# A two-layer-pair transformer in one launch: scores on halves of the array, and a gate/up input without rstd

## The chip, the cores and the metric

The kernel runs on one core of a Trainium2 chip. TensorE multiplies (PE in the rows; PEld is its weight load), VectorE is DVE, ScalarE is ACT, GpSimd is POOL, and SyncE (SP) only issues transfers. The metric is the device time of one launch in microseconds, the median over several runs; lower is better.

## The reference

A sequence of S = 256 tokens of width 1024 passes through four layers, all in fp32. Each layer is a mixer and a feed-forward part, so there are eight parts, s = 0 to 7; even ones are mixers. Every part works on a normalised input and adds a normalised, gated result:

```python
shift, scale, gate = split(c @ mod_w + mod_b, 3)          # s < 4 only
h = rms_norm(x, norm_w[0]) * (1 + scale) + shift          # s >= 4: rms_norm(x) * g
y = mixer(h)  or  (silu(h @ w_gate) * (h @ w_up)) @ w_down   # 1024 -> 2816 -> 1024
x = x + gate * rms_norm(y, norm_w[1])
```

The mixers: s = 0 holds three compressed, selected and windowed attentions of 8 heads (with sinks for one), s = 2 a blockwise attention and a "stick-breaking" one of 8 heads, s = 4 and 6 are "hybrids": dilated attention of 8 heads of 64 with rotary embedding of q and k, beside a gated linear attention of 4 heads. Every attention score is a dot product over 64 elements.

## The kernel before

**Layout.** Activations lie transposed: X, the part's input h and its result Y are [128, 8, 256], feature chunk by token. A weight tile is [128, 2048] in fp32, read through a ring of four buffers (`raw`). Products are made exact enough by splitting each operand into a high part in a rounded format and a low rest: ScalarE writes the high part (`split_high`, L997), VectorE the difference (`split_low`, L1428, shown as L1415), into rings of three buffers (`SPL = 3`). `mm3` (L546) then makes three passes for each block of 128 x 128 weights: high x high, high x low, low x high (L547, L548, L549). A feed-forward part has 22 gate/up tiles ("GU", each gate and up of 128 features, 2 x 8 x 3 = 48 passes of 256 columns) and 16 down tiles, two for each of 8 output chunks.

**Order.** Each engine runs its own program written out by hand, and semaphores join them. `next_tile` on ScalarE and VectorE splits the weights two tiles ahead of the one that is being used (`AHEAD = 3`); the split of tile k waits until the products of tile k - 3 are done. `background` on VectorE lets one half of a side tile (the modulation vectors' products, L1445) run between tiles, until all 40 side tiles are used up early in part 3.

**A part's start.** `residual` (VectorE) makes Y * gate * rstd and adds it to X, chunk by chunk. ScalarE squares each new chunk of X into one of two buffers (`SQ`), TensorE sums the squares over partitions with a matmul by ones (`stat_add`), ScalarE makes rstd with Ln and Exp (`rstd`, L1025 and L1027). Then `make_h`: VectorE writes Y = X * A * rstd, ScalarE HH = round(Y + shift), VectorE HL = Y + shift - HH, and TensorE may begin with a chunk when its HL is there. rstd, RS, is a row per token, equal on all partitions.

**Gate and up.** Gate and up of a tile go to the two halves of one bank of PSUM, six banks in turn. For tile j ScalarE reads gate with Silu (L1087), VectorE multiplies by up (L1602); the high and low parts of the product are made one tile later (`a_high`, `a_low`).

**Scores.** A step of `attend` handles two heads. Their queries lie on partitions 0 to 63 and 64 to 127 of one chunk. The key chunk is written twice by `apart` (L1008), each copy with one half of the partitions multiplied by zero, so that one matmul with the queries as weights and both copies side by side (2 x 256 or 2 x 128 columns, L720) gives both heads' scores in one bank; two banks (4 and 5) alternate. For the hybrids the key is first rotated: `roped` on VectorE, then `later` on ScalarE waits for it and calls `apart`. VectorE reads the scores with the bias and the row minimum (L1644), ScalarE takes Exp (L1121), TensorE transposes (L728), and one of them copies the transposed block (L1658 or L1129, shown as L1006). Between the steps all three engines run pieces of the mixer's remaining projections (`weave`). An fp32 matmul that isn't split by hand shows as two passes in the profile.

```python
def apart(dst, src):
    q.wait_ge(s_con, 16)
    copy(dst[:, 0, :], src, scale=halves[:, 0:1])
    return copy(dst[:, 1, :], src, scale=halves[:, 1:2])
```

## Time and profile before

| | |
|---|---|
| median of 3 runs | 1541.6 us (1538.35 to 1541.94) |
| profiled execution | 1542.1 us, its span 1540.4 us |
| TensorE busy (share of the span) | 1371.5 us (89%) |
| VectorE busy | 918.9 us (60%) |
| ScalarE busy | 663.9 us (43%) |
| mean granted TensorE clock | 0.937 of full |

The span runs from the first instruction to the last end; the run's time has 1.7 us around it. TensorE's busy share is high because passes are pipelined: one of 0.28 us starts every 0.12. So read the times between starts, and the "idle before" of the first pass after a pause. The granted clock is shown as a share of 2.4 GHz; 0.5 is 1.2 GHz. All buffers are called "t" in the rows, all banks of PSUM "bank".

### The profile page before, as it was taken

Reading aid. Unit: us, or ns where it says so; the run is one execution under the profiler, and the core shown is the slowest. Engines: PE = TensorE matmul, PEld = TensorE weight load, DVE = VectorE, ACT = ScalarE, POOL = GpSimd, SP = SyncE. Lnnn points to the kernel's source line nnn. Section 1 sums busy time; section 2 is a strip of 40 time slices with the busy share of each in tenths; the row PEclk is TensorE's granted clock in tenths of the full one; section 3 lists DMA queues with packets and bytes.
Section 4 is the critical chain, followed back from the end, with each engine's and each line's share of the span. In section 5 each row is a group of like instructions: output and inputs, shape, how many; then the busy total and the mean of one; then the engine's idle time right before and its main releaser. Section 6 shows DMA issues by size and latency. Waiting matters only on the chain.

```text
span 1540.4 us, 24353 instructions
## 1 busy us (share of the span) xinstructions
PE 1371.5 (89%) x10356; PEld 1296.1 (84%) x10356; DVE 918.9 (60%) x1493; ACT 663.9 (43%) x1084; POOL 23.1 (2%) x48
## 2 busy tenths in 40 slices
PE   2889789999988788999988978999998888899996
PEld 1778579999877788999978867999997877799996
DVE  5577867775566567554555466555456655655544
ACT  1444344444454535444344454544434444544442
POOL 0000000000000000000000000000000000000000
PEclk9899889999989999999989888999998988899998
DMA  9736427766536443544533223444453322355451
GB/s 387 271 123 249 164 107 268 279 241 225 205 128 251 154 165 137 187 166 149 201 124 136 83 83 110 163 173 160 169 204 110 122 81 82 110 182 176 147 178 57
DMA packets 41192, 258.20 MB, mean 168 GB/s; under 512 B 4587, under 2 KB 6795, under 8 KB 16508
## 3 DMA queue, kind: packets, MB, share of 16 engines
q1 hardware_dynamic: 34320, 211.53, 38.3%
q0 software_dynamic: 5856, 42.21, 7.3%
q10 hardware_dynamic: 908, 2.91, 0.5%
q8 instruction: 82, 1.34, 0.3%
q14 instruction: 26, 0.21, 0.0%
HBM read 255.29 MB, written 1.08 MB: 166 GB/s over the span
## 4 chain that ended last, share of the span: by engine, by line
PE 76%; DVE 12%; ACT 7%; issue 3%; DMA 2%; SPq 0%; DVEq 0%; ACTq 0%
PE bank L547 22%; PE bank L548 22%; PE bank L549 22%; PE bank L552 7%; DVE t L1415 5%; ACT t L997 3%; DVE t L1445 2%; DMA t<-wall 2%; DVE t L1418 2%; ACT t L1006 1%; DVE t L1644 1%; PE bank L720 1%; ACT t L1121 1%; PE bank L698 1%; DVE t L1658 1%
## 5 line engine op out<-in xcount | busy, mean ns | idle before, releaser
L547 PE MATMUL bank<-t 128*128 128x256 f32 x3056 | 882.9, 289 | 37.7 <-DVE t L1415 19.6
L548 PE MATMUL bank<-t 128*128 128x256 f32 x3056 | 875.2, 286 | 0.0
L549 PE MATMUL bank<-t 128*128 128x256 f32 x3056 | 874.6, 286 | 0.0
L1415 DVE TENSOR_TENSOR t<-t 128x256 f32<-128x256 f32 (+7 forms) x553 | 571.9, 1040 | 323.4 <-ACT t L997 304.0
L547 PEld LDWEIGHTS bank<-t 128*128 128x128 f32 x3056 | 596.3, 195 | 45.8 <-issue 32.4
L548 PEld LDWEIGHTS bank<-t 128*128 128x128 f32 x3056 | 595.9, 195 | 1.0 <-issue 0.5
L549 PEld LDWEIGHTS bank<-t 128*128 128x128 f32 x3056 | 595.2, 195 | 0.3
L997 ACT ACTIVATE t<-t 128x2048 fp32r<-128x2048 f32 (+3 forms) x213 | 364.9, 1714 | 51.4 <-PE bank L549 47.0
L552 PE MATMUL bank<-t 128*128 128x64 f32 (+7 forms) x866 | 175.1, 364 | 84.9 <-DMA t<-consts 24.4
L552 PEld LDWEIGHTS bank<-t 128*128 128x128 f32 (+2 forms) x866 | 129.2, 217 | 123.1 <-issue 44.0
L1087 ACT ACTIVATE t<-bank 128x256 f32<-128x256 f32 x88 | 33.8, 384 | 279.5 <-PE bank L549 279.4
L1021 ACT ACTIVATE t<-t 128x256 f32<-128x256 f32 x128 | 51.9, 417 | 214.0 <-DVE t L1610 86.1
L1445 DVE CUSTOM_DVE_ANT_0 t<-t 128x1024 f32<-128x1024 f32 x96 | 116.1, 1219 | 19.9 <-DMA t<-wall 10.1
L1418 DVE SCALAR_TENSOR_TENSOR t<-t 128x256 f32<-128x256 f32 (+3 forms) x188 | 83.3, 471 | 46.3 <-ACT t L1027 40.7
L1415 DVE TENSOR_TENSOR t<-t,bank 128x256 f32<-128x256 f32 (+1 forms) x96 | 41.5, 432 | 96.1 <-ACT t L1087 96.1
L1121 ACT ACTIVATE t<-t 128x128 f32<-128x128 f32 (+1 forms) x96 | 42.9, 448 | 82.6 <-DVE t L1644 80.2
L1006 ACT ACTIVATE t<-bank 128x256 f32<-128x256 f32 (+4 forms) x126 | 42.0, 366 | 81.5 <-PE bank L549 51.7
L1006 ACT ACTIVATE t<-t 128x256 fp32r<-128x256 f32 (+1 forms) x136 | 56.6, 423 | 22.2 <-DVE t L1415 11.7
L728 PEld LDWEIGHTS bank<-t 128*128 128x128 f32 x144 | 18.5, 150 | 37.1 <-ACT t L1006 19.7
L720 PE MATMUL bank<-t 128*128 128x256 f32 (+1 forms) x96 | 43.9, 541 | 2.0 <-ACT t L1006 2.0
L1644 DVE CUSTOM_DVE_ANT_0 t<-bank,t 128x128 f32<-128x128 f32 (+1 forms) x96 | 31.3, 363 | 19.9 <-PE bank L720 19.7
L1415 DVE TENSOR_TENSOR t<-bank,t 128x256 fp32r<-128x256 f32 (+5 forms) x58 | 28.6, 501 | 22.1 <-PE bank L552 20.3
(81 smaller groups left out, 323.3 us busy)
## 6 DMA issues: line engine op xcount, KB each, us to landing
t<-wall SPq DMA_DIRECT2D x150, 1024.0 KB, 4.8
t<-wall SPq DMA_DIRECT2D x64, 704.0 KB, 4.1
t<-wall POOLq DMA_DIRECT2D x40, 1024.0 KB, 5.9
t<-wall SPq DMA_DIRECT2D x6, 512.0 KB, 3.7
t<-scratch SPq DMA_DIRECT2D x1, 2048.0 KB, 9.2
t<-wall SPq DMA_DIRECT2D x2, 576.0 KB, 3.8
t<-xin ACTq DMA_DIRECT2D x1, 1024.0 KB, 9.5
out<-t SPq DMA_DIRECT2D x1, 1024.0 KB, 3.9
```

The source lines that it names most:

```text
L547: e.matmul(out, lh, rh, start=first, stop=False, skip_group_check=True)
L548: e.matmul(out, lh, rl, start=False, stop=False, skip_group_check=True)
L549: return e.matmul(out, ll, rh, start=False, stop=last, skip_group_check=True)
L552: return e.matmul(out, l, r, start=start, stop=stop, skip_group_check=True)
L720: e.matmul(banks[b][:, 0:2 * a.K].rearrange("p (h k) -> p h k", h=2), a.q, a.kz, start=True, stop=True, skip_group_check=True).then_inc(s_ ...
L997: e.activation(wh[k % SPL][:, 0:n], raw[i % RAW][:, 0:n], ACT.Copy).then_inc(s_hi, 1)
L1006: return e.activation(dst, src, ACT.Copy, **how)
L1021: e.activation(SQ[c % 2][:, :], src, ACT.Square).then_inc(s_sq, 1)
L1121: e.activation(P.p[i % 3][:, h * a.K:h * a.K + a.K], P.s[i % 2][:, h * a.K:h * a.K + a.K], ACT.Exp, scale=-1.0, bias=nm, accum_out=a.sum[h ...
L1415: return e.tensor_tensor(out, a, b, op)
L1418: return e.scalar_tensor_tensor(out=out, in0=a, scalar=scalar, in1=b, op0=op0, op1=op1)
L1445: t = e.tensor_tensor_reduce(out=w, in0=w, in1=CB[:, :], scale=1.0, scalar=0.0, op0=ALU.mult, op1=ALU.add, accum_out=MODP[:, 2 * n + c:2 * ...
```

## The change

**Scores.** The key chunk is written once. Each head gets a matmul of its own on 64 of the array's rows (partitions 0 to 63, or 64 to 127), with its own bank: three banks (4, 5 and 7, or 4, 5 and 1 in the hybrids) in turn for the heads. `apart` and `later` are gone, and in the hybrids `roped` writes the key where the scores read it. The stick-breaking scores also run on 64 rows. One transposition ring of the hybrids loses bank 1.

**Feed-forward input.** HH and HL of the feed-forward parts are made from X * A, without rstd and without shift, within the loop that makes X (`scaled_h`, `low`). For s < 4 the shift is appended as two further columns of the moving operand (258 instead of 256), whose "rstd" is 1. VectorE multiplies gate and up by rstd as it reads them from PSUM; ScalarE's Silu then works on SBUF with the shift's product as bias, and VectorE adds it to up as it multiplies. Gate and up have a bank each, three pairs in turn.

**Order.** The first two gate/up tiles are done together, chunk by chunk, with the statistics matmul after each chunk. The split of the third tile moves into the residual loop. In a tile VectorE first reads gate and up, then splits weights, then multiplies, then runs the side step; high and low part of the product follow in the same tile. The modulation vectors of parts 1 and 3 are made before the residual.

```diff
@@ tensor: ffn @@
-                for j in range(FC):
+                n = S + 2 if s < 4 else S
+                def free(j):
+                    b, at_j = 2 * (j % 3), FC * f + j + 1
+                    claim(b)
+                    claim(b + 1)
+                    rel[b] = [(s_gs, at_j)]
+                    rel[b + 1] = [(s_us, at_j)]
+                    return b
...
+                two = []
+                for j in range(2):
                     k, h, l = split_tile("GU")
-                    b = j % 6
-                    claim(b)
+                    two.append((free(j), h, l))
                     q.wait_ge(s_lo, k + 1)
...
+                for kc in range(KC):
+                    q.wait_ge(s_hl, 8 * s + kc + 1)
+                    for b, h, l in two:
+                        for c in range(2):
+                            step(b, h, l, c, kc)
+                    stat_add(2 * s, kc)
+                for j in range(2, FC):
...
@@ tensor: attend @@
-                        b = 4 + i % 2
-                        claim(b)
+                        for h in range(2):
+                            claim(score_bank(m, i, h))
                         if m >= 2:
-                            q.wait_ge(s_rope, 8 * (m - 2) + 2 * a.c + 1)
-                            q.wait_ge(s_kz, 4 * (m - 2) + a.c + 1)
+                            q.wait_ge(s_rope, 8 * (m - 2) + 2 * a.c + 2)
...
-                        e.matmul(banks[b][:, 0:2 * a.K].rearrange("p (h k) -> p h k", h=2), a.q, a.kz, start=True,
-                                 stop=True, skip_group_check=True).then_inc(s_sc, 1)
-                        rel[b] = [(s_sm, 2 * (g0 + i) + 2)]
+                        for h in range(2):
+                            b = score_bank(m, i, h)
+                            mm(banks[b][:, 0:a.K], a.q[h], a.k[h]).then_inc(s_sc, 1)
+                            rel[b] = [(s_sm, 2 * (g0 + i) + h + 1)]
@@ scalar @@
+            def scaled_h(s):
+                if s < 4:
+                    q.wait_ge(s_modrd, 2 * s + 1)
+                    copy(HHX[:, :, S:S + 2], MOD[:, 0:KC].unsqueeze(2).to_broadcast([128, KC, 2])).then_inc(s_sh, 1)
+                    q.wait_ge(s_a4, s + 1)
+                for c in range(KC):
+                    q.wait_ge(s_x, 8 * (s - 1) + c + 1)
+                    o = V_NORM2 + 16 * (s - 4) + c
+                    copy(HH[:, c, :], X[:, c, :], scale=A4[:, c:c + 1] if s < 4 else VEC[:, o:o + 1]).then_inc(s_hh, 1)
+                    square(2 * s, c, X[:, c, :])
+                    if c == 3:
+                        split_high(at.tile + AHEAD - 1)
+                rstd(2 * s)
...
                 for j in range(FC):
-                    k = next_tile()
-                    q.wait_ge(s_grp, GRP_END[k])
-                    if j >= 2:
-                        q.wait_ge(s_pv, FC * f + j - 1)
-                    e.activation(ff.SG[j % 2], banks[j % 6][:, 0:256], ACT.Silu).then_inc(s_si, 1)
-                    if j:
-                        a_high(j - 1)
+                    next_tile()
+                    q.wait_ge(s_gs, FC * f + j + 1)
+                    g = ff.SG[j % 2]
+                    if s < 4:
+                        e.activation(g[:, 0:S], g[:, 0:S], ACT.Silu, bias=g[:, S:S + 1]).then_inc(s_si, 1)
+                    else:
+                        e.activation(g[:, 0:S], g[:, 0:S], ACT.Silu).then_inc(s_si, 1)
+                    if j < FC - 1:
+                        a_high(j)
...
-                    if n >= 5 and n % 2 == 0:
-                        q.wait_ge(s_rope, 8 * layer + n - 4)
-                        apart(hy.KZ[:, (n - 5) // 2, :, :], hy.QP[n % 2]).then_inc(s_kz, 1)
@@ vector: residual @@
+                def low(c):
+                    a = A4[:, c:c + 1] if n < 4 else VEC[:, o2 + c:o2 + c + 1]
+                    q.wait_ge(s_hh, 8 * n + c + 1)
+                    stt(HL[:, c, :], X[:, c, :], a, HH[:, c, :].bitcast(F), ALU.mult, ALU.subtract).then_inc(s_hl, 1)
...
+                    if scaled and c >= 2:
+                        low(c - 2)
+                    if scaled and c == KC - 2:
+                        split_low(at.tile + AHEAD - 1)
@@ vector: ffn @@
+                    tt(g[:, 0:n], gate[:, 0:n], RSX[:, 0:n], ALU.mult).then_inc(s_gs, 1)
+                    q.wait_ge(s_grp, GRP_END[k])
+                    tt(v[:, 0:n], up[:, 0:n], RSX[:, 0:n], ALU.mult).then_inc(s_us, 1)
                     next_tile()
+                    q.wait_ge(s_si, FC * f + j + 1)
+                    q.wait_ge(s_us, FC * f + j + 1)
+                    if s < 4:
+                        stt(v[:, 0:S], v[:, 0:S], v[:, S:S + 1], g[:, 0:S], ALU.add, ALU.mult).then_inc(s_pv, 1)
+                    else:
+                        tt(v[:, 0:S], v[:, 0:S], g[:, 0:S], ALU.mult).then_inc(s_pv, 1)
                     background()
-                    q.wait_ge(s_si, FC * f + j + 1)
-                    if j >= 2:
-                        q.wait_ge(s_al, FC * f + j - 1)
-                    tt(ff.PV[j % 2], ff.SG[j % 2], banks[j % 6][:, 256:512], ALU.mult).then_inc(s_pv, 1)
-                    if j:
-                        a_low(j - 1)
+                    if j < FC - 1:
+                        a_low(j)
```

## Rows read from the trace of the kernel before

**Rows 1.** The page's part 4: shares of the chain that ended last

```profile
PE 76%; DVE 12%; ACT 7%; issue 3%; DMA 2%; SPq 0%; DVEq 0%; ACTq 0%
```

**Rows 2.** Windows: us, each engine's busy time (instructions), PEclk, DMA share, GB/s

```profile
229.00:352.00 123.00, 123.00 (x1027) 123.00 (x1027) 90.21 (x109) 54.52 (x65) 5.83 (x11) 1.00 0.71 260
```

**Rows 3.** TensorE's timeline at the first feed-forward start (start, us), and a window

```profile
209.56 0.28 PE L549 MATMUL bank<-t 128*128 128x256 f32 x1
...
215.27 6.89 PE L552 MATMUL bank<-t 128*128 128x256 f32 x16 [2.87 <-ACT t L1021]
224.91 0.55 PE L547 MATMUL bank<-t 128*128 128x256 f32 x1 [2.76 <-DVE t L1418]
...
243.72 0.28 PE L547 MATMUL bank<-t 128*128 128x256 f32 x1
...
225.00:229.00 4.00, 4.00 (x22) 4.00 (x23) 4.00 (x11) 2.54 (x5) 0.00 (x0) 0.60 0.00 0
```

**Rows 4.** Timelines in the first hybrid mixer's attention, and a window

```profile
882.41 0.91 ACT L1006 ACTIVATE t<-t 128x256 f32<-128x256 f32 x2 [0.78 <-DVE t L1415]
883.23 1.90 ACT L997 ACTIVATE t<-t 128x2048 fp32r<-128x2048 f32 x1
...
882.63 0.95 DVE L1415 TENSOR_TENSOR t<-t 128x256 f32<-128x256 f32 x2
885.16 2.29 DVE L1415 TENSOR_TENSOR t<-t 128x2048 fp32r<-128x2048 f32 x1 [1.58 <-ACT t L997]
...
890.09 0.66 PE L728 MATMUL bank<-t 128*128 128x128 f32 x4 [1.79 <-ACT t L1006]
...
899.26 0.39 PE L547 MATMUL bank<-t 128*128 128x256 f32 x1 [2.12 <-DVE t L1415]
...
900.60:904.10 3.50, 3.50 (x16) 3.19 (x16) 1.25 (x1) 2.21 (x3) 0.00 (x0) 0.51 0.56 236
```

**Rows 5.** VectorE's and ScalarE's timelines at the first feed-forward start

```profile
213.46 0.88 DVE L1418 SCALAR_TENSOR_TENSOR t<-t 128x256 f32<-128x256 f32 x2 [1.97 <-ACT t L1027]
...
214.59 0.48 DVE L1418 SCALAR_TENSOR_TENSOR t<-t 128x256 f32<-128x256 f32 x1
...
215.32 0.48 DVE L1418 SCALAR_TENSOR_TENSOR t<-t 128x256 f32<-128x256 f32 x1
...
222.70 0.42 ACT L1027 ACTIVATE t<-t 128x256 f32<-128x256 f32 x1
...
231.49 1.28 ACT L1087 ACT_TABLE_LOAD   x1
```

**Rows 6.** TensorE's timeline at passes of unlike tile shape, and one line in 0.8 us

```profile
83.80 0.59 PE L720 MATMUL bank<-t 128*128 128x256 f32 x2
84.23 0.27 PE L728 MATMUL bank<-t 128*128 128x128 f32 x1
...
856.65 0.28 PE L549 MATMUL bank<-t 128*128 128x256 f32 x1
856.86 0.48 PE L552 MATMUL bank<-t 64*128 64x128 f32 x2
...
857.28 0.72 PE L552 MATMUL bank<-t 64*64 64x64 f32 x12
...
L552 PE MATMUL bank<-t x13: 311/311/470, 861.5 to 862.6; 64*64 64x64 f32 x8, 64*64 64x128 f32 x4, 64*128 64x128 f32 x1
```

**Rows 7.** Groups by line and shape: count, busy us, mean ns, idle before

```profile
L1415 DVE TENSOR_TENSOR t<-t 128x2048 fp32r<-128x2048 f32 x141 | 323.0, 2292 | 215.2 <-ACT t L997 215.2
L997 ACT ACTIVATE t<-t 128x2048 fp32r<-128x2048 f32 x141 | 268.2, 1903 | 7.0 <-DVE t L2023 4.4 <-PE bank L549 2.6
```

**Rows 8.** Timelines of TensorE and VectorE at one step of the first mixer

```profile
107.25 1.10 PE L720 MATMUL bank<-t 128*128 128x512 f32 x2
111.28 0.66 PE L728 MATMUL bank<-t 128*128 128x128 f32 x4 [2.92 <-ACT t L1006]
...
109.69 0.29 DVE L1644 CUSTOM_DVE_ANT_0 t<-bank,t 128x128 f32<-128x128 f32 x1
```

More of the change, by code:

```diff
@@ L289, in build @@
         s_hh = sem("h_high")
+        s_sh = sem("shift_high")
         s_take = sem("taken")
@@ L440, in bc, with pairs @@
             return ap.unsqueeze(2).to_broadcast([ap.shape[0], ap.shape[1], n])
-        def pairs(m, qt, q, kz, v, bias, ob, sums, grouped=True, sink=None):
+        def pairs(m, qt, q, k, v, bias, ob, sums, grouped=True, sink=None):
             made = []
@@ L470, in ab_steps @@
                     n = 2 * w + qt
-                    two.append(pairs(0, qt, ab.QA, ab.KZ[:, w, :, :], ab.VM[:, :, 128 * w:128 * w + 128],
+                    two.append(pairs(0, qt, ab.QA, ab.K[:, w, :], ab.VM[:, :, 128 * w:128 * w + 128],
                                      lambda h: BIAS[:, h, :], qt, ab.SM[:, 32 + 8 * n:40 + 8 * n]))
@@ L947, in fill2 @@
                     yield from proj_M(m, HY_M[5:], 5, (2, 3))
-                    yield from transposed(m, range(4, 8), (1, 2, 3))
+                    yield from transposed(m, range(4, 8), (2, 3))
                 f = fill1()
@@ L968, in tensor @@
             for s in range(8):
-                if s:
+                if s and s % 2 == 0:
                     for c in range(KC):
@@ L1006, in copy @@
                 return e.activation(dst, src, ACT.Copy, **how)
-            def apart(dst, src):
-                q.wait_ge(s_con, 16)
-                copy(dst[:, 0, :], src, scale=halves[:, 0:1])
-                return copy(dst[:, 1, :], src, scale=halves[:, 1:2])
             def square(which, c, src):
@@ L1041, in make_h, with proj_T @@
                     t.then_inc(s_hh, 1)
-            def proj_T(cols, n0, take, ring, first=False, later=None):
+            def proj_T(cols, n0, take, ring, first=False):
                 for t in range(0, len(cols), 2):
@@ L1053, in proj_T @@
                     yield
-                    if later is not None:
-                        for j in range(parts):
-                            later(n0 + t + j)
             def proj_M(cols, n0, take, ring):
@@ L1140, in take @@
                     if n < 4:
-                        return apart(ab.KZ[:, n - 2, :, :], o)
+                        return copy(ab.K[:, n - 2, :], o)
                     if n < 8:
@@ L1144, in take @@
                     if n == 8:
-                        return apart(ab.KZ[:, 2, :, :], o)
+                        return copy(ab.K[:, 2, :], o)
                     return copy(ab.QB[:, n - 9, :], o, scale=0.125)
@@ L1201, in take @@
                     if n == 0:
-                        return apart(cd.KCZ[:, :, :], o)
+                        return copy(cd.KC[:, :], o)
                     if n < 5:
@@ L1206, in take @@
                         return copy(cd.QD[:, (n - 5) // 2, :], o, scale=0.125)
-                    return apart(cd.KD[:, (n - 5) // 2, :, :], o)
+                    return copy(cd.KD[:, (n - 5) // 2, :], o)
                 def take_m(n, qt):
@@ L1279, in take_m @@
                     return buf[:, qt, 256 * i:256 * i + 256]
-                drain(proj_T(HY_T[:HY_PRE], 0, take, (0, 1, 2, 3), True, later))
+                drain(proj_T(HY_T[:HY_PRE], 0, take, (0, 1, 2, 3), True))
                 def decays():
@@ L1344, in fill1 @@
                     yield from proj_M(HY_M[:2], 0, take_m, (2, 3))
-                    yield from proj_T(HY_T[HY_PRE:HY_PRE + 2], HY_PRE, take, (2, 3), later=later)
+                    yield from proj_T(HY_T[HY_PRE:HY_PRE + 2], HY_PRE, take, (2, 3))
                     yield from proj_M(HY_M[2:5], 2, take_m, (2, 3))
                 def fill2():
-                    yield from proj_T(HY_T[HY_PRE + 2:], HY_PRE + 2, take, (2, 3), later=later)
+                    yield from proj_T(HY_T[HY_PRE + 2:], HY_PRE + 2, take, (2, 3))
                     yield from proj_M(HY_M[5:], 5, take_m, (2, 3))
                     drain(g)
-                    yield from transposed(m, range(4, 8), (1, 2, 3), scale_of=out_norm)
+                    yield from transposed(m, range(4, 8), (2, 3), scale_of=out_norm)
                 def after(a):
@@ L1999, in fill2 @@
                     drain(g)
-                    yield from transposed(m, range(4, 8), (1, 2, 3), scale_of=out_norm)
+                    yield from transposed(m, range(4, 8), (2, 3), scale_of=out_norm)
                 def after(a, g):
@@ L2018, in vector @@
             e.memset(TB, NEG).then_inc(s_ms, 1)
+            e.memset(RSX[:, S:S + 2], 1.0).then_inc(s_dve, 1)
+            own.up()
             for i in range(8):
@@ L2026, in vector @@
             for s in range(8):
-                if s < 4:
+                if s < 4 and s % 2 == 0:
                     modulation(s)
-                make_h(s)
+                if s % 2 == 0:
+                    make_h(s)
                 if s == 0:
@@ L2039, in vector @@
                     gating(s)
+                if s + 1 < 4 and s % 2 == 0:
+                    modulation(s + 1)
                 residual(s)
```

109 lines of the change are left out of this document (72 added, 37 removed).

## The prediction

> **What bounds the kernel now.** I read the page's chain first, for the engine that sets the end: TensorE holds 76% of it [rows 1]. Next the windows by stage, for where TensorE is full and where it waits. In the gate and up tiles of the first feed-forward part it is busy for all of 123 us, at full clock, with VectorE at 90.2 [rows 2]. Such a part is 22 gate/up tiles of 48 passes and 8 down tiles of 66, at 0.12 us 190 us, and there are four, so half of the kernel is TensorE's stream; only what happens before, between and after those streams can be won. Then the timelines, TensorE's first, for the holes in it. From the last output-projection pass at 209.56 to the first gate/up pass at 224.91 it has only statistics to do: 15.35 us [rows 3]. And in each hybrid mixer's attention it waits twice [rows 4]. These are the two places the change can reach.
>
> **A feed-forward start, before.** RMS statistics of the mixer's output, residual, statistics of the new X, rstd at 223.12 [rows 5], h = X * A * rstd, split, first pass at 224.91. The first passes ran slow: the window 225 to 229 has 0.60 of the clock and only 22 passes, against 120 ns each afterwards (1027 in 123 us) [rows 2, 3]. The fourth tile (j = 3) began at 243.72, which is 34.2 us after the last projection pass [rows 3]. That is my yardstick, called L+34.2.
>
> **After.** A tile's chunk needs no rstd. VectorE's residual starts at 213.46, two small operations per chunk in 0.73 us (0.37 each, from 214.59 to 215.32) [rows 5]; with the low part added a chunk takes 1.10. In the ffn parts 1 and 3 the shift columns come first: VectorE waits for ScalarE's copy of them, about one small operation, 0.35. X of chunk 0 is ready about 214.7, ScalarE's high part 0.45 later, VectorE's low part at 215.9. So TensorE starts at L+6.3 instead of L+15.35. From here it isn't all gain:
> - Per chunk TensorE now has 12 passes and one statistics matmul: 12 x 0.12 + 0.43 = 1.87 us at full clock, 3.4 at half (a 256-column fp32 pass took 0.43 at half clock, 16 in 6.89 [rows 3], and two took 0.43 at full clock [rows 6]). Before, the clock was half in the statistics and again in the first passes after the pause; I take the first chunk and most of the second at half clock: 5.7 us instead of 3.7.
> - SQ has two buffers. ScalarE's square of chunk 3 waits for the statistics matmul of chunk 1 (about 222.3), and behind that square stands the new split of tile j = 2, 1.90 [rows 7], ahead of chunk 4's high part, which so comes at 225.1. VectorE has its 2.29 split of the same tile after chunk 4. Low part 5 comes at 229.0; TensorE is through chunk 4 at 227.7 and waits 1.3.
> - Sum to the end of tiles 0 and 1 with all statistics: 5.7 for two chunks, 6 x 1.87 = 11.2 for the others, 1.3 of waiting, 0.5 of hand-overs = 18.7, so T0 = L+25.0 (before, two tiles were done at L+28.4).
> - Now tiles 0 and 1 end together, and the weight ring has three slots: the split of tile 3 can't start before T0, with only tile 2 (48 x 0.12 = 5.76 us) to hide it. What stands before it: rstd 1.2 after the last statistics matmul (215.27 + 6.89 = 222.16 to 223.12, and a hand-over) [rows 3, 5]; ScalarE's table load 1.28 [rows 5]; Silu 0.42; the product on VectorE 0.5; ScalarE's high part of the product 0.4; only then its split of tile 3, 1.9; then VectorE's, 2.3. Together 8.0. TensorE waits 8.0 - 5.76 = 2.2, and tile 3 starts at L+33.0.
> So a start gains 34.2 - 33.0 = 1.2 us, 0.9 where the shift columns wait; 9 us of earlier start end as one. A hole of 2.2 us can bring back the half clock: the stretch of 3.5 us after the 2.12 us hole at 899.26 had 0.51 [rows 4]. That costs up to 1.7 a time; I take 0.7. Four starts: 4.2 - 2.8 = 1.4; bounds a gain of 15 (the hole hidden after all, 4 x 2.2, and chunks not held up, 4 x 1.3) and a loss of 4 (1.7 of half clock each time, and 0.3 more of waiting).
>
> **The streams.** VectorE gains two PSUM reads per tile and loses none but a PSUM operand: 2 x 0.37 to 0.42, 0.8 us. Now it is busy 90.2 of 123 us, 4.2 per tile of 5.76, the side work mostly in it [rows 2]; with this 5.0, under 5.76. The read of tile j, then the split of j + 2: ends 0.8 + 2.3 = 3.1 after tile j, needed at 5.76. Cost 0 while that cover stands; each 0.1 us beyond 5.76 would cost 2.2 per part. Silu from SBUF and the later order of high and low parts lie beside the stream. Two more columns in the 2 x 22 x 48 = 2112 passes of parts 1 and 3: 0 if the pass is bound by its weights, 2/256 of 0.12 us = 0.9 ns each if by columns, 2 us at most; I take 1. Rows of 258 elements have no example in the trace; taken at nothing.
>
> **Hybrid mixers.** The masked key copies go: two per key chunk on ScalarE, 0.91 for a pair, and the wait for the roped key in front of them. At 882.41 the pair starts, after 0.78 of idling for VectorE; the weight split behind it starts at 883.23 and VectorE's at 885.16, VectorE having idled 1.58 since the rope ended (882.63 + 0.95) [rows 4]. Without them ScalarE splits from 881.6, VectorE follows the rope directly: 1.6 earlier. Everything VectorE does next (sums, score reads) moves with it, and so does the 1.79 wait of the transposes at 890.09 [rows 4]. The same pattern leads to the 2.12 wait at 899.26, where the bank claimed is read by a rope queued behind such a split. The two waits give 1.6 + 2.1 = 3.7. The half-clock stretch behind the second (0.51 in 3.5 us) [rows 4] may go with it, worth 1.3; I take half. The second hybrid runs the same code. 2 x 4.3 = 8.6. Bounds: 4 (only the 0.91 pairs count, two per mixer) to 12. In the other mixers 8 copies of 0.42 go, beside TensorE's stream: 0 to 3, taken 0.5.
>
> **Scores on half arrays.** Before: one matmul, two passes; 256 columns from 83.80 to 84.23 = 0.43, so 0.86 for 512 [rows 6]. After: two 64-row matmuls of half the columns. Whether tiles of the array run together: twelve passes on 64 x 64 tiles (8 of 64 columns, 4 of 128) started within 861.8 to 862.6, 0.8 us, where at half clock one after another, at 0.43 per 256 columns, they need 1.7 [rows 6]. So yes, for column halves; I take it for row halves. But the loads aren't hidden: the first 64-row pass starts 0.21 after a normal one instead of 0.12, and two of 128 columns occupy 0.42 to the next start (856.86 to 857.28), not 0.22 [rows 6]. So 0.1 per switch and per load: a pair costs 0.2 + 0.2 + 0.43 = 0.83 for 512 columns (before 0.86), and 0.2 + 0.2 + 0.22 = 0.62 for 256 (before 0.43). 24 x (-0.03) + 24 x 0.19 = 3.8 us of TensorE, plus the eight stick-breaking heads at about 0.5 = 4. Part of it falls into waits that exist; on the path I take 2.5 of the 8. Bounds 0 and, if row halves run one after another, 48 x 0.6 = 29.
> The Trainium skill (TensorEngine Tiling (Array Packing), section Key Properties) says that changing the tiling mode drains the engine and that tiles can load and multiply in parallel. By the second half alone the sum would be 1535 less 2.5 less up to 24 x (0.43 + 0.22) = 15.6, about 1517; the first half speaks against the change, and the page gives no price for the drain. The trace agrees with both, and its 0.1 per switch is the price that I use.
> Three banks for six: the second head of step i + 1 waits for the read of step i's first head. Worst case found: scores at 107.25, read at 109.69, so 2.8 us of new wait, but TensorE's transposes wait to 111.28 in any case [rows 8]. Cost 0.
>
> **Sum.** Against the profiled execution's 1542.1 (span 1540.4): -8.6 - 0.5 - 1.4 + 1.0 + 2.5 = -7.0, that is 1535.1; the median of the runs, 1541.6, is 0.5 lower, which gives 1534.6. Rounded, **1535**.
>
> **Rivals.**
> 1. Forecast: hybrids win, feed-forward starts barely. 0.45, its own range 1530 to 1539.
> 2. The starts win fully: the fourth tile isn't late, chunks flow. 15 - 1.4 more: 1521 to 1528, say 1524. For it: 9 us of earlier start are certain. Against it: the ring of three. 0.16.
> 3. Nothing: the hybrids' waits move to the next one on VectorE, which has the same work as before, and only the 0.91 pairs count: 1541. 0.17.
> 4. Slower: row halves run one after another. 29 instead of 4 us of TensorE, half of it in waits: 1535 + 12 = 1547, up to 1560. It decides from about 0.25 us per step on the path. For it: the order of issue, head after head. Against it: the overlap on column halves. 0.12.
> 5. The third bank's waits aren't absorbed: four such steps at 2 to 2.8, 1545. 0.10.
> Measurements here can't tell 0.3% (4.6 us) from none. Faster: 0.38 of the first, 0.16, 0.02 of the third = 0.56; slower 0.12 + 0.07 = 0.19 with the edge of the others 0.20; within 0.24. Range: without the far end of rivals 2 and 4, 1522 to 1548.
>
> **What would show it.** First gate/up pass about 6.3 us after the last projection pass; a hole of about 2 us before tile 3 in each feed-forward part; no wait at the places of 890.09 and 899.26; a score pair about 0.6 to 0.8 us long with both heads starting near each other; windows of the gate/up stream still all TensorE. Wrong if tile 3 has no hole (too small a gain), if half-array passes start 0.4 apart (too large), or if VectorE exceeds 5.7 us per tile.

## The result, and the profile after

| | before | after |
|---|---|---|
| median | 1541.6 us (4 runs, 1538.35 to 1541.94) | 1525.4 us (4 runs, 1524.33 to 1528.29) |
| ratio, 95% interval | | 0.9903 [0.9891, 0.9915] |
| span of the profiled execution | 1540.4 us | 1523.1 us |
| mean granted clock | 0.937 | 0.937 |
| TensorE / VectorE / ScalarE busy | 1371.5 / 918.9 / 663.9 us | 1364.2 / 966.8 / 658.7 us |

Faster by 16.2 us by the medians, 15.0 by the ratio, where 6.6 were forecast; the range, 1522 to 1548, holds it. In a second set of runs, on another chip, the same kernel had a ratio of 0.9921 [0.9903, 0.9938], which is 12 us.

The page's part 4 of the kernel after, which answers to [rows 1]:

```profile
PE 74%; DVE 14%; ACT 7%; issue 3%; DMA 2%; SPq 0%; DVEq 0%; ACTq 0%
```

**A feed-forward start.** TensorE's timeline, as [rows 3]: the last output-projection pass, the first pass of gate and up, the wait for chunk 5, the last pass of tile 2 and the first of tile 3.

```profile
210.87 0.28 PE L560 MATMUL bank<-t 128*128 128x256 f32 x1
...
217.38 0.56 PE L558 MATMUL bank<-t 128*128 128x258 f32 x1 [3.67 <-DVE t L1462]
...
230.13 0.38 PE L558 MATMUL bank<-t 128*128 128x258 f32 x1 [0.92 <-DVE t L1462]
...
241.47 0.28 PE L560 MATMUL bank<-t 128*128 128x258 f32 x1
244.02 0.36 PE L558 MATMUL bank<-t 128*128 128x258 f32 x1 [2.26 <-DVE t L1459]
```

The first pass stands at L+6.5 (forecast 6.3), L being the last projection pass. Chunk 4's twelve passes and its statistics end so that chunk 5 could have followed at 228.85; it came at 230.13, 1.28 later (forecast 1.3). Tile 3 starts at L+33.15 (forecast 33.0), 2.55 after the pass before it, so 2.43 are lost (forecast 2.2). The other three starts of this profile are shorter, L+32.38, 31.96 and 32.01, at a granted clock of 0.95 where this one has 0.90.

ScalarE's timeline over that pause shows the chain that was summed to 8.0 us: rstd's Ln and Exp, the table load, Silu, the product's high part, and only then the split of tile 3.

```profile
236.03 0.47 ACT L1059 ACTIVATE t<-bank,t 128x256 f32<-128x256 f32 x1 [3.31 <-PE bank L563]
236.53 0.42 ACT L1061 ACTIVATE t<-t 128x256 f32<-128x256 f32 x1
236.97 1.28 ACT L1133 ACT_TABLE_LOAD   x1
238.26 0.51 ACT L1133 ACTIVATE t<-t 128x256 f32<-128x256 f32 x1
239.32 0.42 ACT L1045 ACTIVATE t<-t 128x256 fp32r<-128x256 f32 x1 [0.55 <-DVE t L1462]
239.65 1.90 ACT L1036 ACTIVATE t<-t 128x2048 fp32r<-128x2048 f32 x1
```

VectorE's half of that split follows from 241.58, when ScalarE's is done (239.65 + 1.90); its two reads of gate and up, from 240.69, are over by then. From the first pass of tile 2 (235.64) to tile 3 that is 8.4 us.

**The hybrids' attention.** TensorE's timeline at the two places of [rows 4] that waited 1.79 and 2.12 us:

```profile
886.04 0.66 PE L766 MATMUL bank<-t 128*128 128x128 f32 x4 [0.27 <-ACT t L1045]
...
893.54 0.39 PE L558 MATMUL bank<-t 128*128 128x256 f32 x1 [0.57 <-DVE t L1459]
```

The waits are 0.27 and 0.57 now. The clock changed with them. These windows are first the two stretches from the end of a feed-forward part to the first score read of the hybrid behind it (s = 4, 6), then the two attentions, from the first score read of the first of their eight steps to that of the eighth:

```profile
776.95:873.80 96.85, 82.50 (x574) 74.56 (x573) 53.52 (x101) 40.35 (x68) 0.00 (x0) 0.86 0.31 111
1144.45:1238.80 94.35, 80.07 (x574) 71.82 (x572) 53.26 (x99) 40.35 (x68) 0.00 (x0) 0.89 0.33 114
873.80:903.90 30.10, 29.14 (x225) 25.74 (x226) 21.64 (x55) 17.52 (x48) 0.00 (x0) 1.00 0.38 139
1238.80:1268.90 30.10, 29.13 (x225) 25.73 (x226) 21.63 (x55) 17.50 (x48) 0.00 (x0) 1.00 0.37 138
```

and the same four of the kernel before (which were not among its rows):

```profile
777.38:876.40 99.02, 85.00 (x574) 76.99 (x573) 53.69 (x102) 41.26 (x70) 0.00 (x0) 0.83 0.31 109
1152.57:1249.10 96.53, 82.50 (x573) 74.11 (x572) 53.40 (x100) 41.27 (x70) 0.00 (x0) 0.86 0.31 112
876.40:911.40 35.00, 31.05 (x213) 27.24 (x212) 21.83 (x56) 20.15 (x54) 0.00 (x0) 0.95 0.34 118
1249.10:1284.10 35.00, 31.06 (x213) 27.40 (x212) 21.87 (x56) 20.14 (x54) 0.00 (x0) 0.95 0.34 120
```

Read the number behind the five engines, the granted clock, beside the length. An attention went from 35.0 us at 0.95 to 30.1 at full clock. The stretches ahead of it have the same 574 passes; each 0.03 of clock is 2.2 to 2.5 us of length, in the kernel before already (99.02 and 96.53).

**Score pairs.** TensorE's timeline at a step of 256 keys and one of 128, with what follows each, as [rows 6]:

```profile
85.76 0.27 PE L560 MATMUL bank<-t 128*128 128x152 f32 x1
85.96 0.70 PE L563 MATMUL bank<-t 64*128 64x256 f32 x4
86.59 0.66 PE L766 MATMUL bank<-t 128*128 128x128 f32 x4
...
881.24 0.28 PE L560 MATMUL bank<-t 128*128 128x256 f32 x1
881.44 0.49 PE L563 MATMUL bank<-t 64*128 64x128 f32 x4
881.87 0.33 PE L766 MATMUL bank<-t 128*128 128x128 f32 x1
```

Four passes (two heads of two each) take 0.63 us for 256 keys and 0.43 for 128, with 0.20 from the pass before; the two heads' first passes start 0.007 us apart. So 0.83 and 0.63 in all (forecast 0.83 and 0.62).

### The profile page after: what moved, and what is told of

It reads as the page before. It is cut to its first block, busy times and chain, and to the rows that moved or that the text cites. A ratio compares the mean times of both kernels' runs of the same rounds, so it can differ in the third digit from the quotient of the medians.

```text
span 1523.1 us, 24863 instructions
## 1 busy us (share of the span) xinstructions
PE 1364.2 (90%) x10452; PEld 1299.0 (85%) x10452; DVE 966.8 (63%) x1640; ACT 658.7 (43%) x1062; POOL 23.0 (2%) x48
## 4 chain that ended last, share of the span: by engine, by line
PE 74%; DVE 14%; ACT 7%; issue 3%; DMA 2%; SPq 0%; DVEq 0%; ACTq 0%
PE bank L558 22%; PE bank L559 21%; PE bank L560 21%; PE bank L563 8%; DVE t L1459 7%; ACT t L1036 3%; DVE t L1462 3%; DMA t<-wall 2%; DVE t L1489 2%; PE bank L766 1%; DVE t L1721 1%; ACT t L1045 1%; PE bank L736 1%; ACT t L1169 1%; DVE t L1736 1%
## 5 line engine op out<-in xcount | busy, mean ns | idle before, releaser
L558 PE MATMUL bank<-t 128*128 128x256 f32 (+1 forms) x3056 | 884.1, 289 | 51.2 <-DVE t L1462 29.8
L560 PE MATMUL bank<-t 128*128 128x256 f32 (+1 forms) x3056 | 872.3, 285 | 0.0
L559 PE MATMUL bank<-t 128*128 128x256 f32 (+1 forms) x3056 | 871.7, 285 | 0.0
L1459 DVE TENSOR_TENSOR t<-t 128x256 f32<-128x256 f32 (+7 forms) x583 | 579.1, 1006 | 231.2 <-ACT t L1036 181.8
L558 PEld LDWEIGHTS bank<-t 128*128 128x128 f32 x3056 | 588.1, 192 | 62.9 <-issue 46.7
L559 PEld LDWEIGHTS bank<-t 128*128 128x128 f32 x3056 | 588.9, 193 | 1.3
L560 PEld LDWEIGHTS bank<-t 128*128 128x128 f32 x3056 | 587.7, 192 | 0.3
L563 PE MATMUL bank<-t 128*128 128x256 f32 (+10 forms) x1058 | 208.3, 371 | 75.5 <-DMA t<-consts 24.5
L563 PEld LDWEIGHTS bank<-t 128*128 128x128 f32 (+4 forms) x1058 | 149.7, 221 | 108.9 <-issue 34.4
L1459 DVE TENSOR_TENSOR t<-bank,t 128x256 f32<-128x256 f32 (+6 forms) x234 | 101.5, 441 | 146.2 <-PE bank L560 100.8
L1462 DVE SCALAR_TENSOR_TENSOR t<-t 128x256 f32<-128x256 f32 (+3 forms) x216 | 97.5, 471 | 46.8 <-ACT t L1061 22.3
L1721 DVE CUSTOM_DVE_ANT_0 t<-bank,t 128x128 f32<-128x128 f32 (+1 forms) x96 | 31.3, 363 | 23.4 <-PE bank L563 23.1
L766 PE MATMUL bank<-t 128*128 128x128 f32 x144 | 30.3, 327 | 5.2 <-DVE t L1736 3.7
L1687 DVE COPY t<-bank 128x256 f32<-128x256 f32 x32 | 13.6, 424 | 30.3 <-PE bank L560 30.3
L766 PEld LDWEIGHTS bank<-t 128*128 128x128 f32 x144 | 17.5, 160 | 17.6 <-issue 5.6
L2140 POOL DMA_DIRECT2D t<-wall x40 | 21.3, 532 | 576.7 <-DVE t L1489 529.0
```

Source lines behind the costliest of these rows:

```text
L558: e.matmul(out, lh, rh, start=first, stop=False, skip_group_check=True)
L559: e.matmul(out, lh, rl, start=False, stop=False, skip_group_check=True)
L560: return e.matmul(out, ll, rh, start=False, stop=last, skip_group_check=True)
L563: return e.matmul(out, l, r, start=start, stop=stop, skip_group_check=True)
L766: t = e.transpose(banks[6][:, 128 * k:128 * k + 128], P.p[j % 3][:, 128 * k:128 * k + 128], ident)
L1459: return e.tensor_tensor(out, a, b, op)
```

## The experiments

All have five rounds against the kernel before, save the further profiles of unchanged kernels near the end, which are one execution each. Ratios are to the kernel before on the same chip.

**The scores alone, and the feed-forward part alone.** Each takes its hunks of the diff above and nothing else.

> The kernel before with the scores part of the change alone: one key copy, a 64-row matmul per head, three score banks, no waiting for a masked copy. The feed-forward parts are those of before. Theory A (the gain sits in the mixers and comes from the scores part alone): 15 to 16 us faster than before, 1526, a ratio of about 0.990. Rival B (the mixers gain because the feed-forward part hands over to them at another moment or clock): half of it or less, 1534 or more.

> The kernel before with the feed-forward part of the change alone (input without rstd, first two tiles together, rstd applied at the reads, the new order of splits); scores as before. Theory A: the four starts give about 5 us and the streams take 3.6 back, so 1540, no difference that can be told. Rival B: a gain of 8 us or more, 1533.

Measured: scores alone 0.9944 [0.993, 0.9958], 1530.6 us; feed-forward alone 0.9965 [0.995, 0.9979], 1534.3 us, beside 1539.5 for the kernel before on that chip. Multiplied that is 0.991, so the halves add up. The scores gave 8.9 us, far from theory A's 15 to 16 and a little more than the half that rival B allows; the feed-forward part gave 5.2, between its theory A (nothing to be told) and its rival B (8 or more).

With the scores alone the hybrids' attentions are 30.2 us; with the feed-forward part alone they stay at 34.9. There the four starts sum to 132.3 us, 1.3 less than the average of the kernel before, 133.6 (forecast 4.2). None of its four streams has a half-clock stretch behind the pause, and they sum to 1.6 us less than before. Its other gain, some 4 us, lies in the mixers, whose code it doesn't touch.

**Full array, one key chunk.**

```diff
-    a.kz = (kz if grouped else kz[:, c, :, :])[:, :, 0:a.K]       # before: two masked copies
+    a.kz = (k if grouped else k[:, c, :])[:, 0:a.K].unsqueeze(1).to_broadcast([128, 2, a.K])
...
-    apart(hy.KZ[:, (n - 5) // 2, :, :], hy.QP[n % 2]).then_inc(s_kz, 1)
```

> The kernel before without the masked key copies and without the wait for them, but with one 128-row matmul per step as before: the moving operand reads the one key chunk twice, so each head's scores hold both heads' products (left out: the masking; the amount of TensorE work is that of before). Theory A1 (what gains is the work and the wait taken from ScalarE): 13 to 16 us faster than before, level with x1_scores within 2 us. Rival A2 (the half-array matmuls themselves bring some of it, being shorter): about 9 us faster, and x1_scores 5 or more better than this.

> The kernel after with one full-array score matmul per step in two banks as before, reading the one key chunk twice (left out: the masking of the other head). If half arrays cost as the traces say (0.56 instead of 0.43 us for 256 columns, 0.78 instead of 0.86 for 512) plus a coupling through the third bank in the first mixer, this is 1 to 3 us faster than after. If half arrays pay, it is slower than after.

Measured: on the kernel before 0.993 [0.9914, 0.9946], 1529.0 us; on the kernel after 0.988 [0.9861, 0.9898], 1522.8 us. Attentions are 30.1 us in both, and in the second the hybrids take 162.9 and 160.6 us as with half arrays (163.0 and 160.6). On the kernel before this is 1.6 us faster than the scores part with half arrays, so theory A1 holds in that comparison (its size, 13 to 16, was too large: 10.5). On the kernel after it is 5.7 us faster than half arrays on the same chip, more than the 1 to 3 expected (0.988 against 0.9921, and the intervals don't overlap). Half arrays gain nothing by themselves, then, and cost something; the gain is the missing copies.

About 3 us of the cost lie in the first mixer, 207.4 us here and 210.3 to 210.9 in the profiles of the kernel after. What TensorE waits for there changes too. Waits by the line of TensorE's instruction and by whom it waited for (us in total, times, longest), first the transposes in the kernel before:

```profile
PE bank L728 <- DVE t L1658: 5.7, 4, 2.2
PE bank L728 <- ACT t L1006: 5.7, 4, 2.9
```

and in the kernel after a new wait of the small matmuls for the score reads (L1721), which comes with the third bank, beside the transposes' waits (L766) that are left:

```profile
PE bank L563 <- DVE t L1721: 3.4, 3, 1.4
PE bank L766 <- DVE t L1736: 2.2, 3, 1.5
PE bank L766 <- ACT t L1045: 0.4, 1, 0.4
```

With the full array the new wait is gone and the transposes wait 11.5 us again. The mixer's granted clock is 0.90 then, and 0.83 to 0.85 with half arrays in the kernel after. How the 3 us divide between that clock, the entries of 0.20 us and the bank was not tried.

**The hybrids' copies alone.** As above, in s = 4 and 6 only.

> The kernel before with one change: in the two hybrid mixers the key is rotated straight to where the scores read it, the two copies and their wait are gone, and the full-array matmul reads the one key chunk twice, unmasked (the masking of these scores is left out, so this time is only for the schedule). The other mixers keep masked copies. Theory A: almost all of what the missing copies give (0.993 with the masking gone in every mixer) is the hybrids' waits: 4.9 us in each hybrid's attention, ratio 0.9925 to 0.9945 (8 to 12 us), attention from first to eighth score read 30.1 us instead of 35.0. Theory B: a good part comes from the eight copies of the first two mixers, beside TensorE's stream: ratio 0.995 to 0.997. Theory C: what the hybrids gain beyond 9.8 us in their projections is the clock's doing and comes and goes between kernels: then the parts of the hybrids ahead of the attention lie anywhere from 94 to 99 us.

Measured: 0.9929 [0.9915, 0.9943], 1528.5 us: as much as with the copies gone everywhere, and as theory A has it. The attentions fell to 30.1 us; the eight copies of the other mixers gave nothing to see. The stretches ahead of the attentions stayed long, 98.7 and 98.8 us at a clock of 0.83, so what the kernel after gains there isn't the copies' doing. A further part of the gain is in feed-forward starts, whose code is that of before. This is the last start's window in this kernel:

```profile
1309.37:1341.11 31.74, 24.80 (x168) 21.30 (x167) 21.21 (x41) 16.95 (x29) 0.00 (x0) 0.95 0.29 100
```

and in the kernel before, on which the forecast's yardstick rested:

```profile
1320.79:1355.00 34.21, 27.33 (x167) 23.84 (x166) 21.29 (x41) 16.94 (x29) 0.00 (x0) 0.85 0.27 93
```

The same instructions, 2.5 us apart, at 0.95 and 0.85 of the clock. The kernel after has for the same start

```profile
1305.04:1337.05 32.01, 23.94 (x168) 22.30 (x166) 17.47 (x36) 15.03 (x28) 0.00 (x0) 0.95 0.18 66
```

so at an equal clock the new start is 0.3 longer, not 1.2 shorter. What of this start is lost or won lies in where half-clock stretches fall.

**Is the ring of three the limit?** The fourth tile's split ahead of the first Silu and product, then every split one tile further ahead.

```diff
+                    if j == 0:            # x4; without the condition: the lead
+                        split_high(at.tile + AHEAD - 1)
                     q.wait_ge(s_gs, FC * f + j + 1)
```

> The kernel after with one move: in each feed-forward part the weight split of the fourth tile is issued before the first Silu and before the first product, not behind them. Theory C (the 2.5 us hole before the fourth tile and the half clock behind it are the queue behind the first Silu, as the prediction worked out): the hole goes, 2.5 us and 1.5 of clock in four parts, 10 to 14 us faster than after, about 1513. Rival D (the lag only moves on to the fifth tile): 2 to 5 us faster than after, about 1521.

> The kernel after with the weight splits one tile further ahead in every gate/up tile: tile j + 3 is split right after tile j is read, not tile j + 2. Theory C (both holes, before the fourth and before the fifth tile, are splits queued behind the product of an earlier tile): no hole in the first tiles, no half clock behind one; j3 starts about 29.7 after the last projection pass instead of 32.4 and the stream of 19 tiles takes 109 us; against after 4 x (2.6 + about 1) = 14 us, 1511. Rival D (VectorE has no time left for it where the side work runs): parts 1 and 3 get holes later, gain 8 at most.

Measured: 0.9874 [0.9852, 0.9896], 1518.6 us, and 0.9851 [0.9831, 0.987], 1518.3 us. In both tile 3 starts at L+29.6 to L+31.0. With the single early split the lag moves to the fifth tile, as rival D has it (TensorE's timeline):

```profile
247.87 0.36 PE L558 MATMUL bank<-t 128*128 128x258 f32 x1 [1.56 <-DVE t L1461]
```

and the first two streams take 111.3 and 111.7 us. With the lead they take 109.5 and there is no pause: theory C holds for starts and streams, which together take 15.3 us less than in the second profile of the kernel after, on the same chip. The runs gained only 10.2 us of the 14 expected, since the mixers took 4.7 more. VectorE's reads and splits fit, as its window of the first stream shows (97.0 of 109 us busy, third pair of numbers):

```profile
240.00:349.00 109.00, 109.00 (x910) 109.00 (x909) 96.97 (x144) 52.92 (x61) 5.52 (x11) 1.00 0.74 278
```

This kernel has the mixers' code of the kernel after, yet the stretches ahead of the hybrids' attentions are again as long, and the clock as low, as in the kernel before:

```profile
772.39:870.99 98.60, 84.24 (x574) 76.19 (x573) 53.55 (x102) 40.37 (x68) 0.00 (x0) 0.83 0.31 110
1137.69:1236.20 98.51, 84.23 (x574) 76.17 (x573) 53.29 (x99) 40.37 (x68) 0.00 (x0) 0.83 0.30 109
```

So what the kernel after gains there belongs to no instruction that it changed there. Nor does it take the new mixers: the feed-forward part alone, with the mixers of before, had 96.7 us at 0.86 in both stretches.

**Shift columns, banks, rows.** The kernel after with 256 columns everywhere (the shift is left out); the kernel before with gate and up in separate banks; the kernel before with only h's rows 258 elements apart.

```diff
-                n = S + 2 if s < 4 else S
+                n = S
...
-        HH = sb([128, KC, S], R)          # the third kernel; HL alike
+        HHX = sb([128, KC, S + 2], R)
+        HH = HHX[:, :, 0:S]
```

> The kernel after with 256 instead of 258 columns in all feed-forward parts (left out: the shift's product in parts 1 and 3). From the gate/up streams of the traces, 109.6 us with 258 columns and 108.5 with 256: 1.1 us in each of two parts, 2.3 us in all, below what the times resolve but plain in the streams of parts 1 and 3. If the difference between the streams has another cause (the side work), parts 1 and 3 stay at 109.6.

> The kernel before with one change: gate and up of a tile go to separate banks, three pairs in turn, as after the change. It tells where the new layout's shorter pass comes from (with 256 columns 19 tiles took 108.49 us, before 109.44, which is 1.0 ns per pass). Theory A, the two halves of one bank cost it: here 19 tiles take 108.5 us in all four parts, in sum 0.95 x 22/19 x 4 = 4.4 us less, 1537 us (ratio 0.997). Theory B, it is the operand rows of 258 elements: here 109.44 us as before, ratio 1.0 (0.999 to 1.001). Either way the starts stay as before (first pass 15 us after the last projection pass).

> The kernel before with one change: the rows of h's high and low parts are 258 elements apart instead of 256, with 256 of them used. Theory A, the bank layout makes the shorter pass: 19 gate/up tiles take 109.44 us as before, ratio 1.0. Theory B, the rows make it: 108.5 us in all four parts, the down tiles unchanged at 62.4, and projections of the mixers shorter too by 1 ns per pass of 256 columns, since they read the same buffers: up to 4.4 + 3 us, ratio 0.995 to 0.997.

Measured: 0.9883 [0.9863, 0.9902]; 0.9997 [0.9984, 1.001]; 0.9962 [0.9948, 0.9976]. From tile 3 on, a stream is 108.49 us with 256 columns in the new layout and 109.62 with 258: 1.13 us in 912 passes, 1.24 ns each (forecast 0.9). Separate banks leave 109.44 us as before; the rows shorten it to 108.43 but lengthen the down tiles from 62.34 to 63.23. Windows of stream and down tiles, third kernel and kernel before:

```profile
241.20:349.63 108.43, 108.43 (x915) 108.43 (x914) 78.77 (x97) 46.32 (x57) 5.28 (x10) 1.00 0.75 269
349.63:412.86 63.23, 63.23 (x530) 63.23 (x528) 34.38 (x35) 26.76 (x27) 0.53 (x1) 1.00 0.59 205
```

```profile
243.72:353.16 109.44, 109.44 (x915) 109.44 (x914) 78.70 (x97) 46.24 (x57) 5.30 (x10) 1.00 0.72 266
353.16:415.50 62.34, 62.34 (x529) 62.34 (x528) 34.37 (x35) 26.77 (x27) 0.53 (x1) 1.00 0.59 206
```

Theory B of the last two holds for the streams and fails for the down tiles. Whether the distance of the rows does it, or where later buffers come to lie, was not tried. Without the shift columns the kernel is 5.4 us faster than the kernel after on the same chip, of which the columns explain 2.3; in its profile parts 1 and 3 also have no half clock behind the pause.

**The same kernel twice.** A second set of runs of the kernel after, and then, to see what the clock does without any change, three more profiles of the kernel before and a third of the kernel after.

> The changed kernel once more, so that the next three have it on their chip. If the two halves of the change add up as they stood alone (ratios 0.9944 and 0.9965, product 0.991), it is at 0.991. If they help each other it stays at 0.990 or better.

> The kernel before, profiled a second time. In its first profile three of the four feed-forward starts took 33.9 to 34.2 us at a granted clock of 0.85 and one 32.3 at 0.95, the hybrids ahead of their attentions 99.0 us at 0.83 and 96.5 at 0.86, the second mixer 157.8. Theory A: what the change gained outside the hybrids' attentions is where half-clock stretches fell, and the kernel before can have them either way: here at least one of these eight stretches moves by 1.5 to 3 us in steps of about 2 with its clock. Theory B: these stretches belong to the kernel before: all stay within 0.4 us, and the gain is one of the change.

> The kernel before, profiled a third time; the same two theories as for the second, over the same eight stretches. Attentions 35.0 us and gate/up streams 109.44 in each by both theories.

> The kernel before, profiled a fourth time; the same two theories as for the second, over the same eight stretches.

> The kernel after, profiled a third time. In its two profiles the second mixer took 154.8 and 158.1 us, all else agreed within 0.6. Theory A (the half-clock stretches fall by chance in both kernels): other stretches differ by about 2 here, such as the last hybrid's 160.6 or the starts at 31.95. Theory B (the change fixed where they fall in the hybrids): hybrids again 163.0 and 160.6, starts of s = 5 and 7 again 31.95 to 32.0, and only the second mixer free, 154.8 or 158.1.

Measured (us; L is the last output-projection pass, a mixer is counted from the end of the part before it to L, a start from L to tile 3, a stream from there to the down tiles):

| stretch | before, four profiles | after, three | means: difference |
|---|---|---|---|
| mixer s = 0 | 209.6, 207.2, 209.4, 209.4 | 210.9, 210.3, 210.7 | +1.7 |
| mixer s = 2 | 157.8, 156.0, 156.0, 156.1 | 154.8, 158.1, 155.2 | -0.4 |
| start s = 1 | 34.2, 35.2, 35.3, 35.4 | 33.2, 33.6, 32.2 | -2.0 |
| start s = 3 | 32.3, 32.4, 32.4, 32.4 | 32.4, 32.5, 32.6 | +0.2 |
| start s = 5 | 33.9 each | 32.0, 32.0, 31.9 | -2.0 |
| start s = 7 | 34.2, 31.7, 31.7, 31.7 | 32.0 each | -0.3 |
| ahead of attention, s = 4 | 99.0, 98.8, 98.8, 98.8 | 96.9, 97.0, 97.1 | -1.9 |
| ahead of attention, s = 6 | 96.5, 98.0, 98.0, 98.0 | 94.4, 94.5, 94.4 | -3.2 |
| two attentions | 70.0, 69.4, 69.4, 69.4 | 60.2, 60.4, 60.3 | -9.2 |
| hybrids behind attention | 72.2, 71.9, 71.9, 71.9 | 72.1, 71.9, 72.0 | 0.0 |
| four streams | 437.8 each | 440.7, 441.1, 442.2 | +3.6 |
| four times down | 249.4 each | 250.2 each | +0.7 |
| whole span | 1540.4, 1535.2, 1537.5, 1537.7 | 1523.1, 1527.1, 1524.4 | -12.8 |

The last start of the kernel before, in its second profile:

```profile
1318.17:1349.88 31.71, 24.88 (x167) 21.36 (x166) 21.20 (x41) 16.94 (x29) 0.00 (x0) 0.95 0.27 100
```

So neither theory holds alone. The starts of s = 1 and s = 7, both early mixers and the last hybrid move by 1 to 2.5 us in the unchanged kernel before, and the second mixer by 3.3 in the kernel after; s = 4 ahead of its attention (98.8 to 99.0) and the start of s = 5 (33.9) stay, and so do those of the kernel after. The profile on which the forecast worked was the slowest of the four. A start and its stream have to be read together: in the kernel after, s = 1 took 33.2 and 109.6 us in one profile and 32.2 and 111.1 in another, with one more half-clock stretch ahead of the pause in the one and behind it in the other. The attentions were not quite the 35.0 us each that were expected: that of s = 6 took 34.4 in three of the four.

**The best version.** The lead, and in s = 0 masked copies with the full array as before the change; this computes the reference.

> The kernel after with weight splits one tile further ahead, and in the first mixer (s = 0) masked key copies and full-array score matmuls as before the change; the other mixers keep half arrays. It computes the reference. Theory A: in the first mixer half arrays cost 1.9 to 2.9 us (last projection pass at 210.1 to 210.9 in five kernels with them, 207.4 and 207.6 in the two with full arrays and the new start), so this runs at 1515.5 to 1516.5 us, ratio about 0.9835, with the last projection pass at about 207.5. Theory B: that difference is where half-clock stretches fall, and the split's order moves them again: 1518 us as with the lead alone, ratio 0.985.

Measured: 1515.2 us, 0.9841 [0.9823, 0.9858], the lowest of all, but its interval covers that of the lead alone (0.9851 [0.9831, 0.987]). Its first mixer ends at 208.6, neither at 207.5 nor at 210, so it doesn't decide between the theories: with full arrays that mixer took 207.2 to 209.9 us in ten profiles and with half arrays 210.1 to 210.9 in seven, and the window of s = 0 has a clock of 0.87 to 0.90 in the kernel before, 0.88 here and 0.83 to 0.85 after.

## Why the prediction was right or wrong

- **A feed-forward start, after**: the mechanism was right. First pass, wait for chunk 5, the 8 us chain behind T0 and the pause before tile 3 came within 0.4 us at s = 1, and tile 3 at L+33.15 where 33.0 was said. The mean over all starts and profiles is 32.4. Half clock after the pause came too, in ten of the twelve starts of three profiles: some 16 passes at 0.21 us, 1.5 us a time where 0.7 was taken; it is counted here with the streams. The pause alone doesn't bring it: with the feed-forward part alone all four starts had the pause and none the half clock behind it.
- **The yardstick of the starts**: wrong. One start of four was read, L+34.2, at a clock of 0.85. The one of s = 3 had the same work in 32.3 at 0.95, and the mean of all is 33.4. Without the half clock behind the pause 4.2 us were said for the four, and means give 4.1, but that is two errors of nearly 1 us a start, before and after, which cancel: luck. At a clock of 0.95 the new start gains nothing (31.7 to 31.8 and 32.0 for s = 5 and 7, where s = 5 of before is taken from the kernel without the hybrids' copies; 32.3 and 32.4 for s = 3). The bounds (a gain of 15, a loss of 4) held.
- **The streams**: VectorE stayed below the stream, as said. The two columns cost 1.24 ns a pass, 0.9 said, but the rows of 258, taken at nothing, gave about 1 us back in every part. So the streams' +3.6 us, where 1.0 for the columns and 2.8 for half clock were said, is 0.4 of columns in parts 1 and 3 (109.62 for 109.44, two times), 1.9 gained in parts 5 and 7, and the other 5.1 half clock behind the pause: 0.6, 1.5, 1.5 and 1.5 by means. Starts and streams together gave 0.5 us by means, 0.4 said.
- **Hybrid mixers**: the mechanism was right and its term somewhat small. The two waits of an attention, 2.1 and 1.8 us, became 0.57 and 0.27: 3.1 us, 3.7 said. The rest of the 4.9 is the clock's (0.95 of 35.0 us to full): 1.8 where 0.65 was taken. Two attentions gave 9.8 in the first profiles (9.2 by means), 8.6 said. Rival 3 is out. Not in the sum at all were 4.3 us (5.1 by means) ahead of the attentions. There the number of passes is the same and the clock is higher.
- **Scores on half arrays**: the prices were right, within 0.01 us a pair, and rival 4 is out. By the Trainium skill (TensorEngine Tiling (Array Packing), section Key Properties) different tiles can load and multiply in parallel; for row halves the starts 0.007 us apart agree. The 0.20 us of entry stayed as the price of a switch. The path's cost, 2.5 said, is 1.7 by means in s = 0 and nothing to be seen in s = 2 and in the hybrids; against the full array with one key chunk it is about 3 in s = 0. The third bank brought a new wait of 3.4 us there, and the transposes' fell from 11.4 to 2.6: absorbed, as said, so that nothing of rival 5's size came.
- **Other mixers' copies**, 0.5: nothing was seen.
- **Rival 2**: the measured 1525.4 lies in its 1521 to 1528, but its mechanism didn't come. The pause before tile 3 was there in every start. It takes the lead to close it, and then the starts and streams do gain as it said.

The step that failed is the one that left everything outside the starts and the attentions at nothing ("these are the two places the change can reach"), and behind it the clock: it was priced only at holes that the trace of before showed. By means of the profiles the change gave 12.8 us of span, 7.0 said. The stretches ahead of the hybrids' attentions gave 5.1 of them, with the same 574 passes at a higher clock, and they are nearly all of the 5.8 that were missing; the terms that were in the sum came within 0.8 each. The first pair of profiles gave 17.3 and the first medians 16.2. Of that, some 3 to 4 us are chance: the second mixer's 3.0 in the first pair is 0.4 by means, the last start's 2.2 is 0.3. What repeats in every profile of either kernel is 1.7 to 2.1 ahead of the attention of s = 4, 2.0 to 3.6 ahead of that of s = 6 and 2.0 at the start of s = 5. What sets it stays open. The mixers' code it isn't, since the lead has the same and lost it, and the feed-forward part alone has the old one and gained it in s = 4. One place where it shows is TensorE's first full 15 us behind the end of a feed-forward part. Before s = 4 and 6, windows of the kernel before:

```profile
792.40:807.40 15.00, 15.00 (x105) 14.81 (x105) 8.04 (x14) 6.95 (x13) 0.00 (x0) 0.81 0.28 81
...
1167.60:1182.60 15.00, 15.00 (x117) 14.59 (x118) 8.14 (x15) 8.27 (x13) 0.00 (x0) 0.91 0.33 114
```

and of the kernel after, with 11 passes more in the same time:

```profile
791.95:806.95 15.00, 15.00 (x116) 14.46 (x116) 7.64 (x14) 8.18 (x12) 0.00 (x0) 0.89 0.37 129
1159.45:1174.45 15.00, 15.00 (x128) 14.46 (x128) 9.11 (x14) 8.18 (x12) 0.00 (x0) 1.00 0.42 143
```

The Trainium skill (TensorE: Matmul & The Clock Gate, Part 1) says that the number of slow matmuls at a kernel's start differs from run to run of one kernel and advises not to fit it. The like shows here in the middle of a kernel: the four profiles of the kernel before differ by 5.2 us of span.

## What to carry to other kernels

Take a yardstick from all repeats of a stage, each with its granted clock beside it: where two repeats differ by 2 us at 0.85 and 0.95, compare the changed stage at the same clock. When a step can move work or half clock across its border, as from a start into the stream behind it, compare both together. Copies on the slower path of a chain cost more than their own length when a weight split is queued behind them: 2 pairs of 0.91 us per hybrid were worth 4.9, of which 1.8 by the clock. And when two tiles end together, a ring of three has one tile of cover for the next split; look for the pause one tile later when it is closed.

## What the runs showed of the hardware

- A small fp32 matmul on 64 rows and its neighbour on the other 64 start 0.007 us apart and run together; the entry from full-array passes took 0.20 us instead of 0.12.
- A pass of 256 columns in the rounded format starts every 0.119 or 0.120 us, depending on the layout of the operands in memory: 1.0 us per 912 passes, and the other way, 0.9, on the down tiles.
- One kernel's profiles differ by up to 3.3 us in a stretch and 5.2 in the span, in steps that go with half-clock stretches. Such a step is as large as what the shift columns (2.3 us) or the half-array scores of s = 0 (about 3) cost.
